# Sums of squares before and after the norms as two products of rounded parts

**Profiler page.** How to read it: one execution, slowest core, us unless ns; L and a number is a source line. 1 busy time by engine, 2 the same in 40 slices (tenths; PEclk the granted TensorE clock), 3 DMA queues, 4 the chain that set the end, 5 groups by cost and what they waited for, 6 DMA issues and landing times.

```text
span 2223.0 us, 39637 instructions
## 1 busy us (share of the span) xinstructions
PE 2208.5 (99%) x15576; PEld 1945.1 (87%) x15576; DVE 1628.3 (73%) x2478; ACT 1093.1 (49%) x1715; POOL 13.2 (1%) x22
## 2 busy tenths in 40 slices
PE   9999999999999999999999999999999999999998
PEld 7788899989988989989988877899888888899898
DVE  7675776686877776687767665788896875888895
ACT  6454634453526644354542364544553784544543
POOL 0000000001000000000000000000000000000000
PEclk9999999999999999999999999999999999999999
DMA  4212222223462222322232112233222202322222
GB/s 166 72 66 88 94 104 104 104 96 106 151 204 91 89 101 100 111 95 105 86 121 78 54 53 76 104 104 112 90 101 105 79 30 104 105 95 104 104 96 95
DMA packets 81895, 219.07 MB, mean 99 GB/s; under 512 B 11552, under 2 KB 30440, under 8 KB 81760
## 3 DMA queue, kind: packets, MB, share of 16 engines
q1 hardware_dynamic: 72656, 206.02, 26.9%
q10 hardware_dynamic: 7952, 9.47, 1.4%
q0 software_dynamic: 1152, 1.67, 0.3%
HBM read 212.78 MB, written 4.34 MB: 98 GB/s over the span
## 4 chain that ended last, share of the span: by engine, by line
PE 97%; ACT 1%; DVE 1%; issue 0%; DMA 0%; SPq 0%; DVEq 0%; ACTq 0%
PE bank L638 17%; PE bank L639 16%; PE bank L640 16%; PE bank L850 5%; PE bank L1008 5%; PE bank L853 5%; PE bank L1009 5%; PE bank L854 5%; PE bank L1010 5%; PE bank L966 2%; PE bank L967 2%; PE bank L965 2%; PE bank L660 2%; PE bank L661 1%; PE bank L664 1%; PE bank L1208 1%
## 5 line engine op out<-in xcount | busy, mean ns | idle before, releaser
L638 PE MATMUL bank<-u_hi,w_hi 128*128 128x512 f32 (+1 forms) x1466 | 547.2, 373 | 1.5 <-ACT av L1942 1.2
L639 PE MATMUL bank<-u_lo,w_hi 128*128 128x512 f32 (+1 forms) x1466 | 542.8, 370 | 0.0
L640 PE MATMUL bank<-u_hi,w_lo 128*128 128x512 f32 (+1 forms) x1466 | 542.4, 370 | 0.0
L1524 ACT ACTIVATE w_hi<-raw 128x1024 fp32r<-128x1024 f32 x344 | 361.0, 1054 | 341.2 <-DMA raw<-weights_dram 176.3
L2297 DVE TENSOR_TENSOR w_lo<-raw,w_hi 128x1024 fp32r<-128x1024 f32 x344 | 418.0, 1221 | 97.6 <-ACT w_hi L1524 92.5
L638 PEld LDWEIGHTS bank<-u_hi,w_hi 128*128 128x128 f32 x1466 | 275.4, 188 | 51.1 <-issue 2.0
L640 PEld LDWEIGHTS bank<-u_hi,w_lo 128*128 128x128 f32 x1466 | 275.7, 188 | 47.8
L639 PEld LDWEIGHTS bank<-u_lo,w_hi 128*128 128x128 f32 x1466 | 275.4, 188 | 46.6 <-issue 1.4
L1008 PE MATMUL bank<-hid_hi,w_hi 128*128 128x256 f32 (+1 forms) x616 | 202.3, 328 | 0.0
L1009 PE MATMUL bank<-hid_lo,w_hi 128*128 128x256 f32 (+1 forms) x616 | 202.1, 328 | 0.0
L1010 PE MATMUL bank<-hid_hi,w_lo 128*128 128x256 f32 (+1 forms) x616 | 202.0, 328 | 0.0
(11 more groups left out here) (419 smaller groups left out, 4722.3 us busy)
## 6 DMA issues: line engine op xcount, KB each, us to landing
raw<-weights_dram SPq DMA_DIRECT2D x363, 512.0 KB, 3.3
bz<-gated_dram SPq DMA_DIRECT2D x30, 268.0 KB, 4.4
raw<-weights_dram ACTq DMA_DIRECT2D x13, 512.0 KB, 4.3
gated_dram<-bz SPq DMA_DIRECT2D x8, 274.0 KB, 3.8
h<-x_t_dram SPq DMA_DIRECT2D x8, 256.0 KB, 6.0
raw<-weights_dram SPq DMA_DIRECT2D x4, 256.0 KB, 5.4
out_dram<-m SPq DMA_DIRECT2D x4, 256.0 KB, 2.4
out_dram<-m ACTq DMA_DIRECT2D x4, 256.0 KB, 2.5
```

Source lines behind the costliest of these rows:

```text
L638: pe.matmul(out, wh, xh, start=start, stop=False)
L639: pe.matmul(out, wh, xl, start=False, stop=False)
L640: return pe.matmul(out, wl, xh, start=False, stop=stop)
L1524: act.activation(slot_of(w_hi, s, i), slot_of(raw, s, i), ACT.Copy).then_inc(hi_ready, 1)
```

**Old kernel.**

- median of 3 runs: 2223.76 us (2223.58 to 2223.84)
- the profiled execution's own time: 2225.24 us
- its span: 2223.0 us
- granted TensorE clock, mean: 0.999 of full speed
- TensorE matmul busy: 2208.5 us (99%), 15576 instructions
- TensorE weight load busy: 1945.1 us (87%)
- VectorE busy: 1628.3 us (73%)
- ScalarE busy: 1093.1 us (49%)
- chain that ended last, by engine: TensorE 97%, ScalarE 1%, VectorE 1%

**Computes.**

```python
def rms_norm(x, g):
    xf = x.astype(jnp.float32)
    y = xf * lax.rsqrt(jnp.mean(xf * xf, axis=-1, keepdims=True) + RMS_EPS)
    return (y * g.astype(jnp.float32)).astype(x.dtype)

def first_block(x, ...):
    h = x
    for layer in range(DEPTH):
        u = rms_norm(h, norm_mix_pre[layer])
        m = shortconv_fox_mixer(u, ...) if layer % 2 == 0 else conformer_conv_module(u, ...)
        h = h + rms_norm(m, norm_mix_post[layer])
        f = swiglu_ffn(rms_norm(h, norm_ffn_pre[layer]), w_ffn_in[layer], w_ffn_out[layer])
        h = h + rms_norm(f, norm_ffn_post[layer])
    return h
...
    for layer in range(DEPTH):                     # second block
        ...
            h = h + hgrn2_mixer(rms_norm_2(h, hg_norm[a]), ...)
        ...
            h = h + swa_sink_attention(rms_norm_2(h, attn_norm[bi]), ...)
        h = h + conv_ffn(rms_norm_2(h, ffn_norm[layer]), ...)
    return rms_norm_2(h, final_norm)
```

**Change tried.** The accumulated squares are themselves split: ScalarE writes the rounded part of `acc` to `sum_split`, VectorE the rest, and TensorE multiplies both by ones stored as `fp32r`, in one accumulation. `sum_split` lies on the space of `sq`. A tile of ones of 512 bytes per partition is added, and the tiles behind it move by as much. The companion product is gone. At the full-width sums inside a chunk (`first_whole`) the sum moves from behind step 2 to behind step 4 of 8; the halved sums keep their places. The sums of the last norm, and the sums by token of two norms, stay in `float32`.

```diff
+        with ExitStack() as unsplit:
+            sq = sb("sq", [P, 2, T], F32, unsplit)
+        sum_split = sb("sum_split", [P, 2, T], F32R)
...
+        ones_r = sb("ones_r", [P, P], F32R)
...
             def mean_square(name):
-                pe.wait_ge(acc_ready, ACC[name] + KC - 1)
-                pe.matmul(STAT[:, :], ones[:, :], acc[:, :], start=True, stop=True).then_inc(sum_full, 1)
+                pe.wait_ge(mix_low, MIX_LOW[name] + 1)
+                pe.matmul(STAT[:, :], ones_r[:, :], sum_split[:, 0, :], start=True, stop=False)
+                pe.matmul(STAT[:, :], ones_r[:, :], sum_split[:, 1, :], start=False, stop=True).then_inc(sum_full, 1)
...
-            def post_sums(stat, half, s, beside):
+            def post_sums(stat, half):
                 to = stat_bank(stat, half)[:, tokens(half)]
-                pe.wait_ge(acc_ready, ACC[stat] + 3 + 4 * (half + 1))
-                pe.matmul(to, ones[:, :], acc[:, tokens(half)], start=True, stop=True).then_inc(sum_full, 1)
-                pe.matmul(beside, weight(w_hi, s, 0), slot_of(w_hi, s)[:, 512:512 + HT], start=True, stop=True, skip_group_check=True)
+                pe.wait_ge(mix_low, MIX_LOW[stat] + half + 1)
+                pe.matmul(to, ones_r[:, :], sum_split[:, 0, tokens(half)], start=True, stop=False)
+                pe.matmul(to, ones_r[:, :], sum_split[:, 1, tokens(half)], start=False, stop=True).then_inc(sum_full, 1)
...
             def first_whole(s, out, split):
-                chunk(s, 0, out, u_hi, u_lo, ks=range(2))
+                chunk(s, 0, out, u_hi, u_lo, ks=range(4))
                 mean_square(split)
-                chunk(s, 0, out, u_hi, u_lo, ks=range(2, KC))
+                chunk(s, 0, out, u_hi, u_lo, ks=range(4, KC))
...
+            def high_sum(name):                      # ScalarE
+                act.wait_ge(acc_ready, ACC[name] + KC - 1)
+                act.activation(sum_split[:, 0, :], acc[:, :], ACT.Copy).then_inc(mix_high, 1)
...
             def first_slots(s, stat):
+                high_sum(stat)
                 for n in range(3):
                     slot_over(s + n)
...
+            def high_half_sum(stat, half):
+                act.wait_ge(acc_ready, ACC[stat] + 3 + 4 * (half + 1))
+                act.activation(sum_split[:, 0, tokens(half)], acc[:, tokens(half)], ACT.Copy).then_inc(mix_high, 1)
...
             def boundary(stat, last, s):             # ScalarE
...
+                high_half_sum(stat, 0)
                 half_root(stat, 0)
...
                 keep_pair(stat, 1, 1)
+                high_half_sum(stat, 1)
                 high_part(s + 3)
                 half_root(stat, 1)
...
+                high_sum(split)
                 slot_over(s + 2)
                 root(split)
...
+            act.activation(ones_r[:, :], ones[:, :], ACT.Copy)
...
+            def low_sum(name):                       # VectorE
+                dve.wait_ge(acc_ready, ACC[name] + KC - 1)
+                dve.wait_ge(mix_high, MIX[name] + 1)
+                dve.tensor_tensor(sum_split[:, 1, :], acc[:, :], sum_split[:, 0, :].bitcast(F32), ALU.subtract).then_inc(mix_low, 1)
...
+            def low_half_sum(stat, half):            # the same for tokens(half)
...
             def boundary(stat, s):                   # VectorE
                 for pair in range(2):
                     add_pair(stat, 0, pair)
+                low_half_sum(stat, 0)
                 half_norm(stat, 0, {3: s, 4: s + 1})
                 add_pair(stat, 1, 0)
                 low_part(s + 2)
                 add_pair(stat, 1, 1)
+                low_half_sum(stat, 1)
                 low_part(s + 3)
                 half_norm(stat, 1, {})
...
             sum_squares("a_pre")
+            low_sum("a_pre")
...
             sum_squares("d_pre", range(4, KC))
+            low_sum("d_pre")
```

More of the change, by code:

```diff
@@ L134, with split_counts @@
 MIX_SUM, _ = starts([(l, IN_SUMS[l] + N_BACK_SUM) for l in QUAD_FROM])
-MIX, _ = starts([("head", 2)] + [(l, IN_SPLITS[l] + N_BACK_HIGH) for l in QUAD_FROM])
-MIX_LOW, _ = starts([("head", 2)] + [(l, IN_SPLITS[l] + N_BACK_LOW) for l in QUAD_FROM])
+def split_counts(back):
+    parts = [("head", 2)]
+    for l in QUAD_FROM:
+        halves = 2 if l in "ab" else 0
+        parts += [(f"{l}_pre", 1), (f"{l}_post", halves), (f"{l}_fpre", 1), (l, IN_SPLITS[l] + back), (f"{l}_fpost", halves)]
+    return starts(parts)[0]
+MIX, MIX_LOW = split_counts(N_BACK_HIGH), split_counts(N_BACK_LOW)
 NORMED, _ = starts([(s, KC) for s in MADE_IN])
@@ L231, in build @@
         w_hi = sb("w_hi", [P, RING, D + SLOT_PAD], F32R)
-        sq = sb("sq", [P, 2, T], F32)
+        with ExitStack() as unsplit:
+            sq = sb("sq", [P, 2, T], F32, unsplit)
+        sum_split = sb("sum_split", [P, 2, T], F32R)
         ut = sb("ut", [P, 2, T], F32)
@@ L783, in halved_out @@
                     half_chunk(s + 4 + n, 1, half_bank(stat, 1, n // 2)[:, tokens(n % 2)], xh, xl,
-                               between=(lambda: post_sums(stat, 0, s + 4, half_bank(stat, 1, 1)[:, tokens(0)])) if n == 0 else None, between_at=5).then_inc(slot_done, 1)
+                               between=(lambda: post_sums(stat, 0)) if n == 0 else None, between_at=5).then_inc(slot_done, 1)
             def halved_in(stat, s):
@@ L792, in halved_in @@
                                ready=(lambda k: pe.wait_ge(u_ready, SPLIT[split] + k + 1)) if n == 0 else None,
-                               between=(lambda: post_sums(stat, 1, s + 1, bank[0][:, tokens(1)])) if n == 1 else None, between_at=7)
+                               between=(lambda: post_sums(stat, 1)) if n == 1 else None, between_at=7)
                 for ks in (range(2), range(2, 4), range(4, KC)):
@@ L1073, in feed_forward @@
                         for n in range(HALF - 4, HALF):
-                            back_halved(n, 1, (lambda: post_sums(f"{l}_fpost", 0, s1 + 2 * HALF - 4, bank[6][:, tokens(0)])) if n == HALF - 4 else None, (2, 1))
+                            back_halved(n, 1, (lambda: post_sums(f"{l}_fpost", 0)) if n == HALF - 4 else None, (2, 1))
                         continue
@@ L2188, in _ @@
             square_h("d_pre", "c_ffn", range(4, KC))
+            high_sum("d_pre")
             high_part(SLOT["d_kv"] + 2)
@@ L2367, in half_norm @@
                                .then_inc(u_ready, 1)
+            def low_half_sum(stat, half):
+                t = tokens(half)
+                dve.wait_ge(acc_ready, ACC[stat] + 3 + 4 * (half + 1))
+                dve.wait_ge(mix_high, MIX[stat] + half + 1)
+                dve.tensor_tensor(sum_split[:, 1, t], acc[:, t], sum_split[:, 0, t].bitcast(F32), ALU.subtract).then_inc(mix_low, 1)
             def boundary(stat, s):
@@ L2381, in boundary @@
                 sum_squares(BOUNDARY[stat][3], range(6, KC))
+                low_sum(BOUNDARY[stat][3])
                 low_over(s + 2)
@@ L2606, in feed_forward @@
                 if l in "cd":
+                    low_sum(f"{l}_fpre")
                     first_lows(s0)
```

**Effect.** Run time stayed within half a per cent, up by 0.13%.

| | before | after |
|---|---|---|
| median, 22 runs each | 2223.80 us | 2226.53 us |
| span of the profiled execution | 2223.0 us | 2225.2 us |
| TensorE matmul busy | 2208.5 us | 2202.6 us |

The changed kernel is slower by 0.13%: the ratio is 1.0013, with a 95% interval of 1.0007 to 1.0019. In the two traces TensorE is busy 5.9 us less and the span is 2.2 us longer, so by the profile TensorE is idle about 8 us more.

A forecast was written before the change was run, and what follows sets the result against it. It took TensorE, busy 99% of the span, as the bound. Savings of 3.3 and 3.4 us, together about 6.7 us, were nearly all given back by waits of 5.7 to 6.7 us: 2222.5 us, range 2215 to 2229.

The forecast's parts named there:

- TensorE bounds the kernel: Whole kernel: TensorE is busy 99% of the span, so only its own cost for the sums and its new waits count.
- each full-width sum saves 0.4 us: Full-width sums: two products of rounded parts, 0.46 us, replace 0.87 us; 0.4 us less, eight times, 3.3 us.
- the way over ScalarE and VectorE to a sum takes about 1 us: After the last addition: a ScalarE copy and a VectorE subtraction, 0.44 us each, with hand-overs about 1 us.
- the first halves of the four halved norms would wait 0.95 us each: First halves of post-norms: nothing hides the new way, so about 0.95 us at four sums, 3.8 us.
- the price of the halved sums: Eight halved sums: 3.4 us of work saved, against waits of 3.8 us at first halves and perhaps 1.9 us at second.
- the waits at the four second halves: Second halves of post-norms: a wait of up to 0.7 us, at four sums perhaps 1.9 us.
- the old sum with its companion: Halved float32 sum and companion: 0.65 us to the chunk's next product, against about 0.23 us for two half-width products.
- a later place hides the way to a sum: Pre-norms: moving the sum two steps back should hide the longer way, except at the start, perhaps 1 us.
- the weights of the fourth slot would come late at the start: Start of the kernel: these weights now stand behind the split, costing perhaps 1 us.
- the products lose pace without the companion: Products after the sums: slower without the companion; with TensorE also waiting for inputs, about 2230 us.
- the way to the slower side: Strongest slower case: delayed second halves make TensorE wait for inputs and products lose pace, about 2230 us; slower by over 0.2%: 0.22.
- new waits for the inputs behind the second halves: Each boundary's delayed second half makes TensorE wait for its inputs too; with lost pace, about 2230 us.

**Why the prediction was wrong.**

It forecast 2222.5 us, a little faster than before, and gave the most weight to a change within 0.2%. The kernel came to 2226.53 us: within 0.2% and inside the forecast range of 2215 to 2229, but slower, beyond its interval.

The main cause: splitting the accumulated squares puts a ScalarE copy (0.42 us), a VectorE subtraction (0.42 us) and their hand-overs between the last addition and each of the eight halved sums. TensorE waits for that way, so each halved sum became 0.23 to 0.68 us dearer, 4.8 us in all by the trace, against 2.4 us that the full-width sums gave back. With only the full-width sums split the kernel took 2221.41 us; with the halved sums split as well 2226.53 us.

Point by point:

- That TensorE bounds the kernel and that only its own work and waits count was right. It was busy 5.9 us less in the trace and still ended 2.2 us later.
- That each full-width sum saves 0.4 us was right for most of them (0.87 us in float32 against two products of 0.23 us), but not eight times: ahead of layer d's mixer nothing was gained, because TensorE then waited 0.4 us for the mixer's input, and in one trace of the changed kernel nothing ahead of layer c's either. In the other the first sum of the kernel waited 0.4 us for its split. It came to 2.0 to 2.8 us in place of 3.3. The trace agrees with the Trainium skill, "FP8 and Floating Point Precision", section "TensorE Precision Notes", by which a true FP32 product takes four passes: 0.87 us is 3.8 times 0.23 us.
- That the way over ScalarE and VectorE to a sum takes about 1 us was right: at the first half of the norm after layer a's mixer it took 1.03 us (209.95 to 210.98). That the first halves of the four halved norms would wait 0.95 us each, 3.8 us in all, was right too: TensorE took up these sums 4.4 us late in all, and 0.5 us of that was there before.
- The step that failed is the price of the halved sums, above all of the second halves. The prediction set 3.4 us of saved work against 5.7 us of waits, so +2.3 us; the trace shows +4.76. Three sizes were off. First, about 1.0 us: the waits at the four second halves were put at 1.9 us, and TensorE took up these sums 0.86, 0.44, 0.78 and 0.85 us late, 2.9 us. The prediction's own rows gave this: a way of 1 us less the 0.26 us from the end of the addition to the sum before is 0.74 us, four times 3.0 us; it went below that without a reason. Second, about 0.9 us: the two products after a stop take 0.34 us to the next product of the chunk (210.98 to 211.32), not 0.23. Third, 0.4 us: the old sum with its companion was put at 0.65 us everywhere, which held for the first halves, but at a second half it was 0.55 us (225.73 to 226.28). Counted by place, a first half was forecast at +0.53 us and cost 0.67; a second half was forecast at +0.05 and cost 0.52 on average.
- That a later place hides the way to a sum was the reason for moving the full-width sums. For the halved sums, which the change left in place, it was tried afterwards and did not make the kernel faster. With them put three and four steps later the waits at the sum vanished, and TensorE waited 4.0 us for the low parts of the next matmul's input instead; the kernel took 2227.42 us. At the first half behind layer a's mixer that input had been ready only about 0.3 us early, while the split makes the way from the last addition to the root 0.77 us longer (1.57 us in place of 0.80). With VectorE's subtraction and the second product left out of the halved sums they went from +4.8 to -0.4 us against before, and the kernel took 2223.98 us, against 2226.23 us for the changed kernel beside it.
- That the weights of the fourth slot would come late at the start was wrong in place: TensorE did not wait for those there, but for weights at the start of layer c, 0.43 us idle and 0.69 us in all. That wait is there with only the full-width sums split too, so it does not come from the halved sums.
- That the products lose pace without the companion, named as part of the way to the slower side, is not the cause: with the companion put back behind the split sums the kernel came out no faster (2227.28 against 2226.23 us). The other part of that way, new waits for the inputs behind the second halves, does not show in the changed kernel's traces.

What stays open: with the low part left out, the halved sums were 5.2 us cheaper and the kernel only 2.25 us faster; with the sums put later, they and the waits that came for them were 2.0 us cheaper, and the kernel was no faster at all. The traces put the rest into the spacing of half-width products (0.113 or 0.118 us) and one wait of the convolution in layer b. Both differ between executions of one program, and what sets them was not found, nor whether the edits at the sums have a part in it.

**What to carry to other kernels.**

A cheaper instruction on the busiest engine is paid for with whatever has to be prepared for it: before trading a long product for two short ones and a split, look at how soon its input is ready and how soon its output is needed, at each place where it stands. Where both are tight, moving the product moves much of the wait to what hangs on its output; where the input lies ready, as at most of the full-width sums here, the trade is worth its 0.4 us each time. So take the two kinds of places apart: here splitting the full-width sums alone gave 0.9989 of the time before, and splitting the halved ones as well 1.0013.

**What the runs showed of the hardware that was not expected.**

- A stop of TensorE costs more than its idle time in the profile. At 0.88 us of idle time a halved sum began 1.05 us after its turn, because the profile lets the last product run 0.28 us where the next one would have followed after 0.11 us. The Trainium skill, "Perfetto Trace Analysis", section "Tensor Engine Instruction (MATMUL, LD_WEIGHTS)", says that the ends of matmuls are estimated, which fits; reckon from start to start.
- Half-width products of rounded parts follow each other at 0.113 us in some stretches and 0.118 us in others, at the same granted clock (1.00 of full speed in both), and the same program shows either in the same stretch in two executions. A stretch of about 140 products is worth 0.6 us by this. Of the eight such stretches behind the halved sums four ran at 0.118 us in the trace of before, two and one in the two traces of the changed kernel, and none in that of the kernel with only the full-width sums split; so a difference of about two microseconds between two traces need not come from the change.
- Behind a float32 sum the next product takes 0.31 us to the one after it, in place of 0.11, whichever product it is: the companion, where there is one, takes that price on itself, so leaving it out saved 0.12 us and not its 0.31 (210.39 to 210.70 in the run with only the full-width sums split).
